# Every other row's dot product in part of the U stage: from VectorE to GpSimd and ScalarE

## The chip, the cores and the metric

The kernel runs on one core of a Trainium2 chip. The metric is the device time of one launch in microseconds. The kernel before takes 3602.06 us, the median of three runs (3597.28 to 3604.68).

## The reference, cut to what matters

Two layers, each a mixer, a cross attention to a memory and a feed-forward part. The change lies in the feed-forward part, which picks for each of 512 tokens 16 experts in each of 8 heads out of 16384 experts (128 picks a token):

```python
def peer_ffn(x, w_pq, sub_keys, expert_u, expert_v):
    q = (x @ w_pq).reshape(bsz, seq, PEER_HEADS, 2, PEER_KEY_DIM)
    scores = jnp.einsum('bshcd,hcnd->bshcn', q, sub_keys)
    top_v, top_i = lax.top_k(scores, PEER_TOPK)          # 16 of 128 keys, twice a head
    ...                                                  # 256 sums a head, best 16 of them
    def block(args):                                     # 128 tokens
        xt, it, gt = args
        h = jax.nn.gelu(jnp.einsum('ted,td->te', expert_u[it], xt))
        return jnp.einsum('te,ted->td', gt * h, expert_v[it])
```

`expert_u[it]` are rows of 1024 floats; `h` needs one dot product of such a row with the token's own vector for every pick.

## The kernel before, in words

Three of the four blocks of 128 tokens are computed densely: TensorE multiplies all 16384 expert rows with these 384 tokens, and the picks become a matrix of gates. The first block ("own" tokens, the 128 partitions) is computed sparsely: for each of its 128 picks, GpSimd gathers one row of U per partition by an indirect DMA, and VectorE forms the dot product with the token.

The U stage runs in 128 slots j, one per dense block of 128 experts. In a slot, the DMA queue of SyncE (SP) loads the block (512 KB, tile `wf`, a ring of four, L90), ScalarE (ACT) makes its high half `wh` (L97), VectorE (DVE) its low half `wl` (L103), TensorE (PE) multiplies (L126 to L128), and ScalarE writes the GELU of the result (L2029); SP stores that to `hid` (L1822). The halves made in slot j are those of block j+4: ScalarE's `hidden(j)` (L2024) first waits for PE's slot j, writes the GELU, and then waits for the load of block j+4; VectorE's split of slot j waits for ScalarE's. All queues are in program order.

Beside this VectorE chooses the picks of the three dense token blocks. The slots fall into three periods of 36 (tt = 1, 2, 3), from slot 4, 40 and 76 on: 20 "selection" slots, 4 "pick" slots, 4 that follow, and 8 "chunk" slots in which a one-hot matrix product spreads the gates. In the selection slots of tt = 2 and 3, 12 units of top-16 search are dealt over the 20 slots; in the first 16 of them SP also stores the gates of the token block before, 512 KB each (L1829). In tt = 1 the selection slots have no units.

Between these, `dots(j)` does the dot products of slot j, one instruction each (L2169): row times token, in place, with the sum into a column of `hd`. How many fall into a slot is computed from the room that the slot's other work leaves (`dots_by`); in the selection slots of tt = 2 and 3 it is one, and two in slots 56, 58, 59 and 92, 94, 95. Rows come into a ring of four, `urow`, which lies in the tile that the profile calls xT. GpSimd's loop gathers row i (L2087) when the dot product of row i-4 is done.

What follows selection is `pick(tt)`: VectorE turns the chosen lists into indices and gates in slots 60 to 63 (96 to 99). Its last step lets PE transpose them, and the chunk slots need that. A unit is a pair of searches of 128 or 112 values (L2107 to L2119), every third one with four small sums ahead (L2125).

"Block" below means one selection of units with the pick behind it. There are four, two in each of the two layers. In the profiled execution the selection slots of the first lie in 834 to 911 us, its pick in the 45 us behind; the others' selections lie in 1021 to 1099, 2613 to 2690 and 2800 to 2877 us.

Of the kernel before, what the change touches and what calls it, by code (L numbers as in the profile page):

```python
# [10 lines left out]
ACT = mybir.ActivationFunctionType  # L11
ALU = mybir.AluOpType
# [14 lines left out]
EB = PK  # L27
# [22 lines left out]
RING = 4  # L50
# [37 lines left out]
def load_tile(m, sp, src, r, k):  # L88
    sp.wait_ge(m.split_done, r * RING + k + 1)
    sp.dma_start(m.wf[:, k, :], src).then_inc(m.loaded[k], 16)  # L90
# [1596 lines left out]
R_SEL = 5  # L1687
R_CHUNK = 2
R_PICK = 1
R_TOK = R_SEL + 2 + R_CHUNK  # L1690
R_U = EB // RING
ST_N = NT - 1
R_LAST = R_U - R_PICK - ST_N * R_TOK
GR = 4
# [5 lines left out]
N_SEL = PH * TOP  # L1700
# [37 lines left out]
def dots_by(j):  # L1738

    room = [min(1.1 if storing(i) else 1.9, max(0.0, 5.6 - other_work(i))) for i in range(EB)]  # L1740
    return int(sum(room[:j]) * N_SEL / sum(room) + 0.5)


def dots_of_slot(j):

    return range(dots_by(j), dots_by(j + 1))


def experts(nc, m, a, layer):


# [7 lines left out]
    urow = m.xT[:, :, :].rearrange("p k t -> p (k t)").rearrange("p (g d) -> p g d", g=GR)  # L1759
# [6 lines left out]
    xtok = w.take([D])  # L1766
# [11 lines left out]
    own = s.take([2 * (PK + 2 * N_CAND)])  # L1778
# [12 lines left out]
    uidx, vidx, hd = s.take([N_SEL], U32), s.take([N_SEL], U32), s.take([N_SEL])  # L1791
# [13 lines left out]
    def spread_slots(tt):  # L1805
        base = (R_PICK + (tt - 1) * R_TOK + R_SEL + 2) * RING
        return range(base, base + R_CHUNK * RING)
# [4 lines left out]
    def sync(sp):  # L1812
        sp.wait_ge(m.mem_yl, KT)
        sp.dma_start(keys, a.keys[layer]).then_inc(m.keys_in, 16)
        with sp.Fori(0, R_PQ) as r:
            for k in range(RING):
                load_tile(m, sp, a.proj[layer, r * RING + (T_PQ + k)], r + R_0, k)

        def keep(j):

            sp.wait_ge(m.tile_out, N_PQ + j + 1 + 2)
            sp.dma_start(m.hid[j], gst[j % RING]).then_inc(m.g_out[j % RING], 16)  # L1822
            for tt in range(1, NT):
                c = j - spread_slots(tt).stop
                if c in range(STORES):
                    i = slice(c * EB // STORES, (c + 1) * EB // STORES)
                    sp.wait_ge(m.staged, tt * CPT + 2)
                    done = m.gates_head if tt == NT - 1 and c < HEAD else m.gates_out
                    sp.dma_start(m.gates[i, :, (tt - 1) * P:tt * P].rearrange("i j t -> j i t"), stage[:, i, :])\  # L1829
                        .then_inc(done, 16)  # L1830

        for j in range(EB):
            if j >= LATER:
                keep(j - LATER)
            load_tile(m, sp, a.experts[layer, j], R_0 + R_PQ + j // RING, j % RING)

        def block(g, k):
            load_tile(m, sp, a.experts[layer, g * RING + (EB + k)], g + (R_0 + R_PQ + R_U), k)
            sp.wait_ge(m.gw_used, g * RING + (k + 1))
            sp.dma_start(gw[:, k, 0, :], m.hid[g * RING + k]).then_inc(m.gw_in[k], 16)  # L1840
            sp.dma_start(gw[:, k, 1, :], m.gates[g * RING + k]).then_inc(m.gw_in[k], 16)

        sp.wait_ge(m.gates_out, 16 * STORES * (ST_N - 1))
        sp.wait_ge(m.gates_head, 16 * HEAD)
        for k in range(RING):
            sp.wait_ge(m.g_out[k], 16 * 2 + 1)
        for g in range(2):
            for k in range(RING):
                if EB + g * RING + k - LATER < EB:
                    keep(EB + g * RING + k - LATER)  # L1850
                block(g, k)
        sp.wait_ge(m.gates_out, 16 * (STORES * ST_N - HEAD))
        for k in range(RING):
            sp.wait_ge(m.g_out[k], 16 * R_U + 1)
        with sp.Fori(2, R_U // 2) as g:
            for k in range(RING):
                block(g, k)
        sp.wait_ge(m.dots, N_SEL)
        sp.dma_start(m.xT[:, :, :], m.xsave.rearrange("p (k t) -> p k t", k=KT)).then_inc(m.x_back, 16)
        with sp.Fori(R_U // 2, R_U) as g:  # L1860
            for k in range(RING):
                block(g, k)
        for k in range(RING):
            load_tile(m, sp, a.tiles[layer * N_PROJ + (N_PROJ + k)], R_0 + R_PQ + 2 * R_U, k)
# [132 lines left out]
    def scalar(act):  # L1997
        AF = nc.scalar.activation
# [25 lines left out]
        def hidden(j):  # L2024

            r, k = R_PQ + j // RING, j % RING
            act.wait_ge(m.tile_used, (R_0 + r) * RING + k + 1 + RING)
            act.wait_ge(m.g_out[k], 16 * (j // RING) + 1)
            AF(gst[k], B[k % 2][:, 0:ND], ACT.Gelu_apprx_tanh, scale=UNSCALE).then_inc(m.tile_out, 1)  # L2029
            split_high(m, act, r + R_0 + 1, k)  # L2030
# [11 lines left out]
        for j in range(EB):  # L2042
            for tt in range(NT):
                if j == pick_slot(tt) + 2:
                    act.wait_ge(m.best, tt + 1)
                    AF(gate, gate, ACT.Exp).then_inc(m.gate_e, 1)
                if tt and j == pick_slot(tt) + RING + TURN:
                    act.wait_ge(m.sel_turned, tt)
                    AF(firstT, B[2][:, 0:P], ACT.Copy).then_inc(m.sel_high, 1)
                    AF(secondT, B[2][:, P:2 * P], ACT.Copy).then_inc(m.sel_high, 1)  # L2050
                    AF(ghi, B[2][:, 2 * P:3 * P], ACT.Copy, scale=GS).then_inc(m.sel_high, 1)
                    if tt > 1:
                        act.wait_ge(m.gates_out, 16 * STORES * (tt - 1))
            if j == EB - 2:
                act.wait_ge(m.dots, N_SEL)
                AF(hd, hd, ACT.Gelu_apprx_tanh).then_inc(m.dots_gelu, 1)
            hidden(j)
            if j >= EB - RING + 1:
                product_high(0, j - (EB - RING + 1))
            for tt in range(1, NT):  # L2060
                slots = spread_slots(tt)
                if j in slots:
                    for c in range(CPH):
                        n = (j - slots.start) * CPH + c
                        act.wait_ge(m.spread, (tt - 1) * CPT + n + 1 + 2)
                        dst = stage.rearrange("p i t -> p t i")[:, n * TC:(n + 1) * TC, :]
                        AF(dst, m.ps[:, 4 + 2 * (n % 2):6 + 2 * (n % 2), :].rearrange("p z (t i) -> p (z t) i", i=P),  # L2067
                           ACT.Copy, scale=1 / GS).then_inc(m.staged, 1)
# [11 lines left out]
    def gpsimd(pool):  # L2080
        pool.wait_ge(m.idx_ready, 1)
        pool.wait_ge(m.x_saved, 16)
        pool.wait_ge(m.xtok_in, 1)
        for i in range(N_SEL):
            if i >= GR:
                pool.wait_ge(m.dots, i - GR + 1)
            pool.indirect_dma_start(urow[:, i % GR, :], None, a.urows,  # L2087
                                    bass.IndirectOffsetOnAxis(ap=uidx[:, i:i + 1], axis=0))\
                .then_inc(m.u_in[i % GR], 16)
        pool.wait_ge(m.gates_head, 16 * HEAD)  # L2090
        rows = a.experts.rearrange("l e p d -> (l e p) d")
        for i in range(N_SEL):
            if i >= GR:
                pool.wait_ge(m.added, i - GR + 2)
            pool.indirect_dma_start(vrow[:, i % GR, :], None, rows,  # L2095
                                    bass.IndirectOffsetOnAxis(ap=vidx[:, i:i + 1], axis=0))\
                .then_inc(m.v_in[i % GR], 16)
        ln_pool(m, pool, m.ln_ffn, par)

    def vector(dve):  # L2100
# [63 lines left out]
        def dots(j):  # L2164

            for i in dots_of_slot(j):
                row = urow[:, i % GR, :]
                dve.wait_ge(m.u_in[i % GR], layer * (16 * N_SEL // GR) + (16 * (i // GR) + 16))
                STT(row, row, 1.0, xtok, ALU.mult, ALU.mult, accum_out=hd[:, i:i + 1]).then_inc(m.dots, 1)  # L2169
# [199 lines left out]


SETUP_SEMAPHORES = "s_x s_small s_pool s_ang s_sin xh_done".split()
LATE_SEMAPHORES = "mo_half zeroed".split()


NORM_SEMAPHORES = "res_added sum centred sq var sd params out even even_out odd_out low".split()
# [2 lines left out]
def program(nc, inputs, out, depth=DEPTH):  # L2378
    with ExitStack() as ctx:
# [8 lines left out]
        m = Named()  # L2388
# [20 lines left out]
        for name in ("mix", "mem", "ffn"):  # L2409
            n = Named()  # L2410
            own = [ctx.enter_context(nc.semaphore(f"ln_{name}_{x}")) for x in NORM_SEMAPHORES]
# [31 lines left out]
        with ExitStack() as first:  # L2443
            own = [first.enter_context(nc.semaphore(name)) for name in SETUP_SEMAPHORES]
# [4 lines left out]
            setup(nc, m, a)  # L2449
            end_stage(nc, m)  # L2450
        own = [ctx.enter_context(nc.semaphore(name)) for name in LATE_SEMAPHORES]
        m.mo_half, m.zeroed = own
        nums += [s.num for s in own]
        m.sem_first, m.sem_last = min(nums), max(nums)
        assert m.sem_last - m.sem_first + 1 == len(set(nums))
# [117 lines left out]
```

## Time and profile before

| | |
|---|---|
| median of three runs | 3602.06 us |
| the profiled execution, device time | 3591.6 us |
| its span in the profile | 3589.9 us |
| PE, DVE, ACT, POOL busy | 92%, 78%, 41%, 28% |
| TensorE clock granted, mean | 0.974 |
| the page's DMA tenths in the slices of 808 to 1167 us (U stage, layer 1) | 8, 7, 9, 9 |

The profile is one execution. Busy shares are means over stages with different limits; what a microsecond of one engine is worth is read from the stage: which wait ends last there. A row of the timeline gives start, length, engine, line, operation, tiles, and in brackets the idle time of the engine before it and what ended that.

### The profile page before, as it was taken

How to read it: one execution, taken by the hardware profiler on the slowest of the kernel's cores; microseconds unless marked ns; L12 is line 12 of the kernel's file. 1: busy time of each engine (PE TensorE's matmuls, PEld its weight loads, DVE VectorE, ACT ScalarE, POOL GpSimd, SP SyncE). 2: the span in 40 equal slices, each digit the busy share in tenths (PEclk: the TensorE clock that was granted, in tenths of full speed). 3: DMA queues.
4: the chain of work that ended last, by engine and by line, in shares of the span. 5: the costliest groups of instructions: out<-in, count | busy, mean ns of one | idle time of the engine just before them, and what ended most of it. 6: DMA issues, size and time to landing. Idle time of an engine off the chain costs nothing. (4 is left out here: it accounts for less than half of the span.)

```text
span 3589.9 us, 59281 instructions
## 1 busy us (share of the span) xinstructions
PE 3299.4 (92%) x20434; PEld 1997.3 (56%) x20434; DVE 2805.6 (78%) x5304; ACT 1485.2 (41%) x2028; POOL 990.6 (28%) x754
## 2 busy tenths in 40 slices
PE   7998989989797999999889899899797979999996
PEld 3554655656464656666445455656565646566663
DVE  6776458888889688888858763588888886888887
ACT  4334434444453533333343443333534444433333
POOL 1510100332323134444324010005232231344442
PEclk9999999999899999999999999999998989999998
DMA  5102312878778799999640022229696978999995
GB/s 178 37 1 71 118 59 103 306 274 298 288 273 313 255 390 378 379 385 369 225 149 18 1 94 94 84 98 363 221 347 234 326 257 301 394 373 385 379 368 188
DMA packets 386936, 841.00 MB, mean 234 GB/s; under 512 B 33376, under 2 KB 232032, under 8 KB 386016
## 3 DMA queue, kind: packets, MB, share of 16 engines
q1 hardware_dynamic: 312480, 565.39, 44.3%
q0 software_dynamic: 73728, 268.47, 19.7%
q10 hardware_dynamic: 576, 5.37, 0.4%
q8 instruction: 64, 1.05, 0.1%
q14 instruction: 88, 0.72, 0.1%
HBM read 732.14 MB, written 106.95 MB: 234 GB/s over the span
## 5 line engine op out<-in xcount | busy, mean ns | idle before, releaser
L126 PE MATMUL ps<-xh,wh 128*128 128x384 f16 (+2 forms) x3008 | 1015.4, 338 | 92.7 <-DVEq L1209 47.3
L103 DVE SCALAR_TENSOR_TENSOR wl<-wf,wh 128x1024 f16<-128x1024 f32 x656 | 803.7, 1226 | 368.5 <-ACT wh L97 348.4
L97 ACT ACTIVATE wh<-wf 128x1024 f16<-128x1024 f32 x656 | 690.3, 1053 | 903.4 <-PE ps L1972 524.9
L127 PE MATMUL ps<-xl,wh 128*128 128x384 f16 (+2 forms) x3008 | 1014.4, 337 | 0.0
L128 PE MATMUL ps<-xh,wl 128*128 128x384 f16 (+2 forms) x3008 | 1013.3, 337 | 0.0
L1970 PE MATMUL ps<-work,wh 128*128 128x384 f16 x2048 | 667.7, 326 | 6.0 <-DVE work L2301 3.9
L1972 PE MATMUL ps<-work,wl 128*128 128x384 f16 x2048 | 667.6, 326 | 0.0
L1971 PE MATMUL ps<-work,wh 128*128 128x384 f16 x2048 | 667.6, 326 | 0.0
L2087 POOL DMA_INDIRECT xT<-urows,small x256 | 351.6, 1374 | 1031.0 <-DVE xT L2169 791.2
L2095 POOL DMA_INDIRECT work<-experts,small x256 | 441.0, 1723 | 601.0 <-DVE work L2310 591.5
L126 PEld LDWEIGHTS ps<-xh,wh 128*128 128x128 f16 x3008 | 297.3, 99 | 324.0 <-DVEq L1209 48.1
L128 PEld LDWEIGHTS ps<-xh,wl 128*128 128x128 f16 x3008 | 297.1, 99 | 224.2 <-issue 8.7
L127 PEld LDWEIGHTS ps<-xl,wh 128*128 128x128 f16 x3008 | 297.0, 99 | 216.9 <-issue 8.3
L2310 DVE SCALAR_TENSOR_TENSOR work<-work,small 128x1024 f32<-128x1024 f32 x256 | 328.8, 1284 | 97.5 <-DVE work L2301 96.8
L2169 DVE SCALAR_TENSOR_TENSOR xT<-xT,work 128x1024 f32<-128x1024 f32 x256 | 310.3, 1221 | 63.6 <-DMA xT<-urows,small 59.3
L1970 PEld LDWEIGHTS ps<-work,wh 128*128 128x128 f16 x2048 | 200.3, 98 | 142.1 <-issue 6.3
L1972 PEld LDWEIGHTS ps<-work,wl 128*128 128x128 f16 x2048 | 200.4, 98 | 132.4
L1971 PEld LDWEIGHTS ps<-work,wh 128*128 128x128 f16 x2048 | 200.4, 98 | 130.8
L2029 ACT ACTIVATE work<-ps 128x384 f32<-128x384 f32 x192 | 93.7, 488 | 326.0 <-PE ps L128 294.1
L2067 ACT ACTIVATE work<-ps 128x1024 f32<-128x1024 f32 x96 | 184.1, 2012 | 72.6 <-PE ps L1953 72.5
L1952 PE MATMUL ps<-work,sq 128*128 128x128 f16 x768 | 114.4, 238 | 83.7 <-DVE sq L2267 83.7
L1952 PEld LDWEIGHTS ps<-work,sq 128*128 128x128 f16 x768 | 102.7, 147 | 92.7 <-DVE sq L2267 90.0
(400 smaller groups left out, 3959.7 us busy)
## 6 DMA issues: line engine op xcount, KB each, us to landing
wf<-experts SPq DMA_DIRECT2D x512, 512.0 KB
wf<-proj SPq DMA_DIRECT2D x144, 512.0 KB
gates<-work SPq DMA_DIRECT2D x96, 512.0 KB
work<-hid SPq DMA_DIRECT2D x256, 192.0 KB
work<-gates SPq DMA_DIRECT2D x256, 192.0 KB
hid<-work SPq DMA_DIRECT2D x192, 192.0 KB
hid<-small SPq DMA_DIRECT2D x64, 192.0 KB
xsave<-xT ACTq DMA_DIRECT2D x2, 2048.0 KB, 6.5
```

Source lines behind the costliest of these rows:

```text
L97: m.nc.scalar.activation(m.wh[:, slot, :], m.wf[:, k, :], ACT.Copy, scale=WS).then_inc(m.high_done, 1)
L103: m.nc.vector.scalar_tensor_tensor(m.wl[:, slot, :], m.wf[:, k, :], WS, m.wh[:, slot, :], ALU.mult, ALU.subtract).then_inc(m.split_done, 1)
L126: m.nc.tensor.matmul(out, wh[:, k, :], xh[:, k, 0:n], start=(k == order[0]), stop=False)
L127: m.nc.tensor.matmul(out, wh[:, k, :], xl[:, k, 0:n], start=False, stop=False)
L128: last = m.nc.tensor.matmul(out, wl[:, k, :], xh[:, k, 0:n], start=False, stop=(k == order[-1]))
L1970: MM(out, m.wh[:, k, c], ph[:, k, :], start=first, stop=False)
L1971: MM(out, m.wh[:, k, c], pl[:, k, :], start=False, stop=False)
L1972: done = MM(out, m.wl[:, k, c], ph[:, k, :], start=False, stop=last)
L2087: pool.indirect_dma_start(urow[:, i % GR, :], None, a.urows, bass.IndirectOffsetOnAxis(ap=uidx[:, i:i + 1], axis=0))\
L2095: pool.indirect_dma_start(vrow[:, i % GR, :], None, rows, bass.IndirectOffsetOnAxis(ap=vidx[:, i:i + 1], axis=0))\
L2169: STT(row, row, 1.0, xtok, ALU.mult, ALU.mult, accum_out=hd[:, i:i + 1]).then_inc(m.dots, 1)
L2310: STT(acc, row, wd[:, bass.ds(i, 1)], acc, ALU.mult, ALU.add).then_inc(m.added, 1)
```

## The change

Ten selection slots of every block (the odd ones: 41, 43, ... 59 and 77, 79, ... 95) give up their first dot product, 20 rows a layer, 40 in all. Such a row is multiplied with the token on GpSimd, in place, after the gather two rows later has been issued and its own row has landed. ScalarE then sums it with a copy that accumulates, after `hidden` of the slot after. The gather that reuses the place in the ring waits for ScalarE's semaphore instead of VectorE's. The rows are 45, 47, ... 59, 62, 65 and 81, 83, ... 95, 98, 101. In slots 59 and 95, which have two rows, the second stays on VectorE.

```diff
+ASIDE = {dots_of_slot(j).start: j for j in range((R_PICK + R_TOK) * RING, EB - R_LAST * RING)
+         if (j - R_PICK * RING) % (R_TOK * RING) < R_SEL * RING and j % 2 and dots_of_slot(j)}
+def done_aside(i):
+    return sum(x <= i for x in ASIDE)
...
             if j == EB - 2:
-                act.wait_ge(m.dots, N_SEL)
+                act.wait_ge(m.dots, N_SEL - len(ASIDE))
                 AF(hd, hd, ACT.Gelu_apprx_tanh).then_inc(m.dots_gelu, 1)
             hidden(j)
+            for i, at in ASIDE.items():
+                if at + 1 == j:
+                    act.wait_ge(m.row_product, done_aside(i))
+                    AF(urow[:, i % GR, :], urow[:, i % GR, :], ACT.Copy, accum_out=hd[:, i:i + 1]).then_inc(m.dots_aside, 1)
...
             if i >= GR:
-                pool.wait_ge(m.dots, i - GR + 1)
+                if i - GR in ASIDE:
+                    pool.wait_ge(m.dots_aside, done_aside(i - GR))
+                else:
+                    pool.wait_ge(m.dots, i - GR + 1 - done_aside(i - GR))
             pool.indirect_dma_start(urow[:, i % GR, :], None, a.urows,
                                     bass.IndirectOffsetOnAxis(ap=uidx[:, i:i + 1], axis=0))\
                 .then_inc(m.u_in[i % GR], 16)
+            if i - 2 in ASIDE:
+                row = urow[:, (i - 2) % GR, :]
+                pool.wait_ge(m.u_in[(i - 2) % GR], layer * (16 * N_SEL // GR) + (16 * ((i - 2) // GR) + 16))
+                nc.gpsimd.tensor_tensor(row, row, xtok, ALU.mult).then_inc(m.row_product, 1)
...
             for i in dots_of_slot(j):
+                if i in ASIDE:
+                    continue
```

SP's wait ahead of the restore of xT counts both semaphores; two semaphores are new.

GpSimd's order in the U stage, before: 128 gathers in a row, then those of V.

```order
L2087 DMA xT<-urows,small 128x1024 x128
L2095 DMA work<-experts,small 128x1024 x128
```

After, from the start of the stage:

```order
L2105 DMA xT<-urows,small 128x1024 x48
L2110 ISA
L2111 TENSOR_TENSOR xT<-xT,work 128x1024
L2105 DMA xT<-urows,small 128x1024 x2
L2111 TENSOR_TENSOR xT<-xT,work 128x1024
L2105 DMA xT<-urows,small 128x1024 x2
L2110 REGISTER_ALU
L2111 TENSOR_TENSOR xT<-xT,work 128x1024
L2105 DMA xT<-urows,small 128x1024 x2
L2111 TENSOR_TENSOR xT<-xT,work 128x1024
L2105 DMA xT<-urows,small 128x1024 x2
```

Each multiplication of 128x1024 stands behind the gather two rows later and ahead of all gathers after that.

VectorE's order at the end of slot 59 (and 95), up to the pick: the last searches of the unit, the slot's dot products, the pick's first instructions. Before, with rows 65 and 66 as the `x2`:

```order
L2112 MATCH_REPLACE small<-small 128x112
L2116 MAX small<-small 128x8 x2
L2119 MAX_INDEX small<-small 128x8 x2
L2169 SCALAR_TENSOR_TENSOR xT,small<-xT,work 128x1024 x2
L2221 TENSOR_TENSOR rs<-small 128x128
L2224 CAST small<-small 128x256
```

After:

```order
L2134 MATCH_REPLACE small<-small 128x112
L2138 MAX small<-small 128x8 x2
L2141 MAX_INDEX small<-small 128x8 x2
L2193 SCALAR_TENSOR_TENSOR xT,small<-xT,work 128x1024
L2245 TENSOR_TENSOR rs<-small 128x128
L2248 CAST small<-small 128x256
```

Row 65 is gone from VectorE's queue, and the pick begins one instruction earlier.

ScalarE's order around the pick's exponential (slots 58 to 62), after; before, it is the same without the L2072 rows, with L2029 for L2040 and L2046 for L2057:

```order
L2040 ACTIVATE work<-ps 128x384
L97 ACTIVATE wh<-wf 128x1024
L2072 ACTIVATE xT,small<-xT 128x1024
L2040 ACTIVATE work<-ps 128x384
L97 ACTIVATE wh<-wf 128x1024
L2040 ACTIVATE work<-ps 128x384
L97 ACTIVATE wh<-wf 128x1024
L2072 ACTIVATE xT,small<-xT 128x1024
L2040 ACTIVATE small<-ps 128x384
L97 ACTIVATE wh<-wf 128x1024
L2057 ACT_TABLE_LOAD
```

The accumulating copy stands behind the split of an even slot and needs no table load of its own.

## Rows read from the trace of the kernel before

**Rows 1.** The page's groups: line engine op, tiles xcount | busy, mean ns | idle before.

```profile
L103 DVE SCALAR_TENSOR_TENSOR wl<-wf,wh 128x1024 f16<-128x1024 f32 x656 | 803.7, 1226 | 368.5 <-ACT wh L97 348.4
L2169 DVE SCALAR_TENSOR_TENSOR xT<-xT,work 128x1024 f32<-128x1024 f32 x256 | 310.3, 1221 | 63.6 <-DMA xT<-urows,small 59.3
```

**Rows 2.** Windows: slots 40 to 59, then slots 60 to 68.

```profile
core 0: us, PE busy (x) PEld busy (x) DVE busy (x) ACT busy (x) POOL busy (x), PEclk, DMA share, GB/s
834.00:911.00 77.00, 76.67 (x472) 45.96 (x470) 68.55 (x229) 26.53 (x38) 26.92 (x18) 1.00 1.06 380
911.00:956.00 45.00, 35.62 (x195) 19.96 (x195) 40.54 (x91) 17.42 (x26) 20.79 (x14) 0.92 0.88 318
```

**Rows 3.** Groups of VectorE in 834 to 911 us: the split.

```profile
L103 DVE SCALAR_TENSOR_TENSOR wl<-wf,wh 128x1024 f16<-128x1024 f32 x19 | 23.2, 1222 | 12.4 <-ACT wh L97 12.4
```

**Rows 4.** Groups of ScalarE in 834 to 911 us: its split.

```profile
L97 ACT ACTIVATE wh<-wf 128x1024 f16<-128x1024 f32 x19 | 20.0, 1052 | 24.8 <-DMA wf<-experts 24.8
```

**Rows 5.** Timeline of VectorE, splits of slots 51, 53, 56, 57, 58.

```profile
879.39 1.22 DVE L103 SCALAR_TENSOR_TENSOR wl<-wf,wh 128x1024 f16<-128x1024 f32 x1 [1.60 <-ACT wh L97]
...
888.40 1.22 DVE L103 SCALAR_TENSOR_TENSOR wl<-wf,wh 128x1024 f16<-128x1024 f32 x1 [1.89 <-ACT wh L97]
...
901.73 1.23 DVE L103 SCALAR_TENSOR_TENSOR wl<-wf,wh 128x1024 f16<-128x1024 f32 x1 [0.99 <-ACT wh L97]
...
907.72 1.22 DVE L103 SCALAR_TENSOR_TENSOR wl<-wf,wh 128x1024 f16<-128x1024 f32 x1
908.86 1.22 DVE L2169 SCALAR_TENSOR_TENSOR xT<-xT,work 128x1024 f32<-128x1024 f32 x1
...
910.92 1.22 DVE L103 SCALAR_TENSOR_TENSOR wl<-wf,wh 128x1024 f16<-128x1024 f32 x1 [0.83 <-ACT wh L97]
```

**Rows 6.** Timeline of ScalarE, the split of slot 58.

```profile
909.83 1.06 ACT L97 ACTIVATE wh<-wf 128x1024 f16<-128x1024 f32 x1 [4.16 <-DMA wf<-experts]
```

**Rows 7.** Timeline of VectorE, slot 59 and the start of the pick.

```profile
916.82 1.22 DVE L103 SCALAR_TENSOR_TENSOR wl<-wf,wh 128x1024 f16<-128x1024 f32 x1
917.96 0.59 DVE L2125 TENSOR_TENSOR small<-small 128x64 f32<-128x64 f32 x4
...
920.89 1.23 DVE L2169 SCALAR_TENSOR_TENSOR xT<-xT,work 128x1024 f32<-128x1024 f32 x1
...
922.04 1.22 DVE L2169 SCALAR_TENSOR_TENSOR xT<-xT,work 128x1024 f32<-128x1024 f32 x1
923.19 0.08 DVE L2169 DVE_READ_ACCUMULATOR xT<-xT,work 128x1 f32 x1
```

**Rows 8.** Timeline of GpSimd: the gathers of rows 64 to 67.

```profile
906.93 1.68 POOL L2087 DMA_INDIRECT xT<-urows,small  x1 [4.99 <-DVE xT L2169]
908.91 1.98 POOL L2087 DMA_INDIRECT xT<-urows,small  x1 [0.30 <-issue]
911.19 1.76 POOL L2087 DMA_INDIRECT xT<-urows,small  x1 [0.30 <-issue]
916.03 1.68 POOL L2087 DMA_INDIRECT xT<-urows,small  x1 [3.08 <-DVE xT L2169]
```

**Rows 9.** Timeline of GpSimd, the gather of row 76.

```profile
946.17 1.68 POOL L2087 DMA_INDIRECT xT<-urows,small  x1 [2.25 <-DVE xT L2169]
```

**Rows 10.** Timeline of VectorE, row 76's dot product.

```profile
955.36 1.22 DVE L2169 SCALAR_TENSOR_TENSOR xT<-xT,work 128x1024 f32<-128x1024 f32 x1 [3.75 <-DMA xT<-urows,small]
```

**Rows 11.** Timeline of GpSimd in the mixer: elementwise products and sums.

```profile
147.39 1.07 POOL L1184 TENSOR_TENSOR small<-rs,small 128x512 f32<-128x512 f32 x1
148.54 1.40 POOL L1185 TENSOR_TENSOR xh<-xh,small 128x512 f32<-128x512 f32 x1
```

**Rows 12.** Timeline of VectorE beside rows 11.

```profile
147.71 2.57 DVE L1201 TENSOR_TENSOR work<-work,before 128x128 f32<-128x128 f32 x4
...
152.36 0.28 DVE L1207 TENSOR_TENSOR work<-work 128x128 f32<-128x128 f32 x1
```

**Rows 13.** Groups of ScalarE by form: the read of an accumulator.

```profile
L1051 ACT ACTIVATION_READ_ACCUMULATOR work<-ps,small 128x1 f32 x48 | 9.2, 193 | 0.0
```

More of the change, by code:

```diff
@@ L1857, in sync @@
                 block(g, k)
-        sp.wait_ge(m.dots, N_SEL)
+        sp.wait_ge(m.dots, N_SEL - len(ASIDE))
+        sp.wait_ge(m.dots_aside, len(ASIDE))
         sp.dma_start(m.xT[:, :, :], m.xsave.rearrange("p (k t) -> p k t", k=KT)).then_inc(m.x_back, 16)
@@ L2371 @@
 SETUP_SEMAPHORES = "s_x s_small s_pool s_ang s_sin xh_done".split()
-LATE_SEMAPHORES = "mo_half zeroed".split()
+LATE_SEMAPHORES = "mo_half zeroed row_product dots_aside".split()
 NORM_SEMAPHORES = "res_added sum centred sq var sd params out even even_out odd_out low".split()
@@ L2451, in program @@
         own = [ctx.enter_context(nc.semaphore(name)) for name in LATE_SEMAPHORES]
-        m.mo_half, m.zeroed = own
+        m.mo_half, m.zeroed, m.row_product, m.dots_aside = own
         nums += [s.num for s in own]
```

## Prediction

> **What bounds the kernel now.** I read the page's groups first. They say what the change touches: a dot product on VectorE, line 2169, is 1.22 us long and there are 256 of them, 310 us of the span [rows 1]. Forty leave VectorE. At full price that would be 49 us, and the question is how much of VectorE's time decides anything where they stood.
>
> The windows come next. In slots 40 to 59 of a block the TensorE is busy 76.7 of 77 us, VectorE 68.6 of 77, and the DMA share is 1.06 at 380 GB/s: TensorE and the DMA engines are full, VectorE is not. In the stretch behind, the pick, TensorE falls to 35.6 of 45 us and VectorE is busy 40.5 of 45: there VectorE is what everybody waits for [rows 2]. So the change acts in a stretch in which VectorE is not the first limit, just ahead of one in which it is.
>
> Then the waits of the first stretch. VectorE idles 12.4 of the 77 us ahead of its splits, all of it for ScalarE's half [rows 3], and ScalarE idles 24.8 us ahead of its own, all of it for the load of `wf` [rows 4]. The timeline places them. Early in the stretch VectorE waits because it is ahead of TensorE. From slot 51 on TensorE is no longer the reason: VectorE's splits wait 1.60, 1.89, 0.99 and 0.83 us in slots 51, 53, 56 and 58 [rows 5], and the last of these follows a split of ScalarE that had stood 4.16 us for the load of its block [rows 6]. The gate stores, the loads and the gathers together fill the DMA engines until then. After slot 58 VectorE doesn't wait for ScalarE again before the pick: its split of slot 59 at 916.82 follows the one of slot 58 by its own work, and the pick begins at 923.19 [rows 5, 7]. From there every microsecond of VectorE's is one of the kernel's, in each of the four blocks.
>
> **The change, part by part.** *Dot products taken off VectorE.* Back to back one costs the distance from its start to the next start: 922.04 less 920.89 is 1.15 us [rows 7] (the 1.22 us overlap the next instruction a little). Nine of a block's ten stand ahead of the last wait, at 910.92. The ninth of them, row 62, ran from 908.86, in the gap-free piece just ahead of that wait [rows 5]. Taking these away makes the waits longer by what they cost: VectorE comes earlier to a half that isn't there, since the load that ScalarE waits for was issued by SP in the order of a full DMA queue. Value 0; the load hides it. What it would be worth if the loads came earlier too is a rival below. The tenth, row 65 in slot 59 (95), stands behind the last wait and ahead of the pick. It is worth the whole 1.15 us.
>
> *The multiplication on GpSimd.* Before has none of 128x1024. The nearest row is a product of 128x512 that took 1.07 us with nothing in its way [rows 11]; twice that is 2.15 us. What matters is what it does to VectorE. Beside a GpSimd product of 128x512 that runs from 148.54 for 1.40 us, four VectorE products of 128x128 take 2.57 us, where one alone takes 0.28 [rows 11, 12]: four would be 1.1, so 1.4 us were spent standing. A VectorE instruction that reads two SBUF tiles stands while GpSimd's product runs, and the splits and dot products are of this kind. That gives bounds for each multiplication: 0 where VectorE is in its searches, which read one tile, or waits anyhow; 2.15 us where the multiplication starts just ahead of a split or a dot product.
>
> The Trainium skill has a rule for it (SBUF — State Buffer, Who interferes with whom): a VectorE instruction with two SBUF inputs and a GpSimd instruction that reads SBUF exclude each other for the whole instruction, and whoever starts first blocks the other. The trace agrees: 1.4 us of standing beside a product of 1.40 us [rows 11, 12].
>
> Where do they start? I follow block 1. The gather of row 64 is issued at 906.93 for 1.68 us [rows 8], so row 62's multiplication could start at 908.6. VectorE is in the split of slot 57 until 908.9 [rows 5]; after it it has nothing to do before 910.92. The multiplication fills 908.9 to 911.1 and holds the split of slot 58 by 0.2 us. Row 65's needs its row: the gather, at 908.91 before [rows 8], now waits for the multiplication ahead and goes at 911.1. From release to use a gather takes 9.2 us at worst (946.17 to 955.36, a dot product that stood 3.75 us for it [rows 9, 10]); I take 7.6, since that row stood in the fullest stretch and here the stores have just ended; row 65 then lands at 918.7. The multiplication then runs to 920.9, under the searches, which in slot 59 run from 918.55 (917.96 and the four sums' 0.59) to 920.89 [rows 7]. VectorE has nothing to lose there. Row 66's gather moves by 1.7 us, from 911.19 [rows 8] to 912.9, lands at about 920.5 and is used at 921: about 0.05 us, which I count as nothing. Sum of a block: -1.15 + 0.2 = -0.95, rounded to -0.9 for row 66's margin. Were the multiplication of row 65 a little earlier, it would start behind the split of slot 59, at 918.0, hold the four sums, and cost 2.15: +1.2 for the block instead of -0.9. That and the same at slot 58 are the bounds.
>
> *The accumulating copy on ScalarE.* A copy of 128x1024 is 1.05 us (its split [rows 4]) and the read of the sum 0.19 [rows 13]: 1.25 us, ten times a block, 12.5 us on an engine that idles 24.8 us for loads in the same stretch [rows 4]. Behind a waiting copy stand ScalarE's next GELU and the next split. The last one is the tight one: row 65's waits for the multiplication until 920.9 and ends at 922.2, ahead of slot 61's GELU. TensorE's slot 63 waits for that bank, but VectorE's pick doesn't: it has its own work until the split of slot 61. Value 0, with up to 1 us a block if TensorE should then be late for the transposes.
>
> *The new waits on GpSimd.* Gathers 49, 51, ... wait for ScalarE's copy instead of VectorE's dot product. Both come about one slot after the row's own, so they move by 1 to 2 us. A gather has lead: row 66's, issued at 911.19, is used at 922.04, 10.9 us later [rows 7, 8], against the 9.2 of the slowest [rows 9, 10]. Value 0.
>
> Sum: 4 x -0.9 = -3.6 us. Against the profiled execution, 3591.6 us (span 3589.9 and 1.7 around it), that is 3588.0. The profiled execution is 10.5 us under the median of the runs, so the same step from 3602.06 gives 3598.5.
>
> **The rivals.** *A: the earlier dot products count too.* If the halves in slots 51 to 58 came late because VectorE was late, taking work off it would pull the loads forward. Then six dot products a block count, those of slots 49 to 59: 6 x 1.15 x 4 = 27.6 us, 3574.5. For it: a load waits until VectorE has split the block before it in the ring. Against it: the DMA share of 1.06 over the whole stretch [rows 2], and ScalarE's 4.16 us for a load [rows 6]. A part of it, 8 to 15 us, is likelier than the whole.
>
> *B: slower, by the multiplications that hold VectorE behind its last wait.* The place is slots 58 and 59 (94, 95). If row 62's multiplication starts just ahead of the split of slot 58 it costs 2.15 us, since the 1.15 saved was lost in the wait; if row 65's starts ahead of the sums or of row 66's dot product, the block loses 2.15 - 1.15 = 1.0 more. Together 3.1 us a block, 12.6 us in all: 3614.7. With one of the two the block ends at +1.0 to +1.2 in place of -0.9, 4 to 5 us in all, 3606 to 3607, which no measurement here tells from nothing; it takes both. It decides from the point at which the multiplication starts 1 us later (row 62) or 0.7 us earlier (row 65) than I reckon, which is little; and gathers vary by more than that. Against it: both pieces have free room, 2 us of waiting and 2.3 us of searches. Ahead of slot 58 the same standing, at most 10 x (2.15 - 1.15) = 10 us a block, is under the 12.4 us that VectorE idles [rows 3].
>
> The Trainium skill speaks against the change (GPSIMD Engine Reference, Engine selection): element-wise work on two inputs belongs on VectorE, GpSimd being about half as fast. Here 2.15 against 1.15 us. By that rule alone all forty would cost 1.0 us each, 40 us; the idle time of rows 3 says most of it isn't felt.
>
> *C: nothing arrives.* Gain and standing cancel; 3602, within the forecast's own bounds.
>
> **How the numbers follow.** A measurement here tells 0.2%, 7.2 us, from no change. My forecast with C: 0.62. A: 0.19. B: 0.19. Of A nearly all is over 7.2 us: faster 0.18. Of B I give two thirds to both holds together: slower 0.13. The rest is same, 0.69. The range goes from 3587, which takes in the forecast and the near part of A, to 3609, which takes in B with one of its holds in every block and both in some.
>
> **What would show it.** Right: in the profile after, the wait ahead of the split of slot 58 has grown from 0.83 to about 2 us (less what the multiplication holds), VectorE's total in that line's waits has grown by 8 to 12 us a block, and from the start of slot 58's split to the pick's first instruction it is 11.1 to 11.4 us where it was 12.3 (910.92 to 923.19). The GpSimd multiplication takes 2.1 us alone and more where it meets a split. Wrong, toward A: the splits of slots 51 to 58 come earlier against TensorE. Wrong, toward B: splits or dot products in slots 58 and 59 of 2 to 3.3 us instead of 1.22. Wrong altogether: a multiplication of over 4 us, which would make ScalarE's copies late and TensorE wait for its banks.

## The result: slower by 0.36%, and what the profile shows

| | before | after |
|---|---|---|
| median of 12 runs | 3599.57 us | 3610.26 us |
| ratio, 95% interval | | 1.0036 [1.0023, 1.0049] |
| span of the profiled execution | 3589.9 us | 3618.8 us |

The ratio is 13 us [8, 18]; the two medians alone lie 10.7 us apart, inside that interval. The profiled execution of after is the slowest of its twelve. Of the 28.9 us between the two spans 12.4 lie outside the U stages (4.85 ahead of the first, 7.6 between the two), which the change doesn't touch, so the spans aren't compared here, only stretches.

The page's groups after, for [rows 1] and the new lines (busy, mean ns of one | idle before):

```profile
L103 DVE SCALAR_TENSOR_TENSOR wl<-wf,wh 128x1024 f16<-128x1024 f32 x656 | 823.3, 1257 | 379.9 <-ACT wh L97 366.1
L2193 DVE SCALAR_TENSOR_TENSOR xT<-xT,work 128x1024 f32<-128x1024 f32 x216 | 269.0, 1255 | 65.9 <-DMA xT<-urows,small 62.1
...
L2111 POOL TENSOR_TENSOR xT<-xT,work 128x1024 f32<-128x1024 f32 x40 | 97.7, 2441 | 8.0 <-DMA xT<-urows,small 7.4
```

VectorE's dot products fell from 310.3 to 269.0 us. Its splits, of which none was added, grew from 803.7 to 823.3 us: they are held while a multiplication runs on GpSimd. The prediction had foreseen holds of this kind, up to 10 us a block, as hidden by waits. What it hadn't foreseen is seen in GpSimd's timeline ahead of the first selection (start, length, idle before):

```profile
782.79 1.15 POOL L2105 DMA_INDIRECT xT<-urows,small  x1 [1.73 <-DVE xT L2193]
784.84 2.92 POOL L2111 TENSOR_TENSOR xT<-xT,work 128x1024 f32<-128x1024 f32 x1 [0.91 <-DMA xT<-urows,small]
```

The gather at 782.79 is row 47's. It is the last one before the ring stands still until slot 40 (the next gather is at 844.82), and it is released by a dot product of slot 31. Row 45's multiplication stands right behind it. So it runs not in the selection slots but between VectorE's splits of slots 31 and 32, in the chunk slots of the period before. VectorE there, after:

```profile
784.25 0.68 DVE L2291 TENSOR_TENSOR sq<-work,rs 128x1024 f16<-128x1024 f16 x1
784.85 0.68 DVE L2287 TENSOR_TENSOR work<-iota_rep,rs 128x1024 f16<-128x1024 f16 x1
785.45 2.85 DVE L2288 TENSOR_TENSOR work<-iota_two,rs 128x1024 f16<-128x1024 f16 x1
788.23 0.68 DVE L2290 TENSOR_TENSOR sq<-work,rs 128x1024 f16<-128x1024 f16 x1
...
797.90 1.23 DVE L103 SCALAR_TENSOR_TENSOR wl<-wf,wh 128x1024 f16<-128x1024 f32 x1 [2.44 <-ACT wh L97]
```

One of VectorE's products for the one-hot matrices, 0.68 us long in its neighbours, takes 2.85: it is held 2.17 us. There VectorE works without a pause and TensorE waits for it, so nothing hides the hold. The same stands at 974.02 (row 81, between the splits of slots 67 and 68), 2581.34 and 2770.00: four holds, 2.85 or 2.86 us each. The same stretch before, from the same product to the same split (9.85 us, where after it is 12.45):

```profile
779.97 0.68 DVE L2264 TENSOR_TENSOR work<-iota_two,rs 128x1024 f16<-128x1024 f16 x1
...
789.82 1.23 DVE L103 SCALAR_TENSOR_TENSOR wl<-wf,wh 128x1024 f16<-128x1024 f32 x1 [2.02 <-ACT wh L97]
```

From the split of slot 31 to that of slot 32, and from that of slot 67 to that of slot 68, it is 7.17 or 7.18 us before and 9.35 after, in both layers. A whole period from slot 0 to 40, GELU to GELU, is 195.10 and 195.44 us before (layers 1 and 2) and 198.25 and 198.59 after; from slot 40 to 76 187.13 and 186.91, and 190.21 and 189.94. That is 3.0 to 3.2 us four times, 12.4 us: the size of the loss. Single periods scatter, though: in the kernels of this case that have no hold there, 0 to 40 takes 194.4 to 195.9 us (198.9 once) and 40 to 76 takes 184.5 to 187.1. So the 3.1 is good to about 1 us, and what supports it is that it is alike four times and that the measured ratio agrees.

**The other 0.9 us of each.** A hold is 2.17 and costs 3.1. The split behind it waits longer too, 2.44 us against 2.02, and in slot 69 3.41 against 2.55. It waits for ScalarE's half, ScalarE waits for TensorE's slot, and TensorE is at its lower clock for longer. Windows before, then after (start and end of the window, length, PE busy and count, PEld, DVE, ACT, POOL, granted clock, DMA share, GB/s), in block 1 (slots 68 and 69):

```profile
971.00:972.00 1.00, 1.00 (x5) 0.49 (x4) 1.00 (x3) 1.00 (x1) 0.00 (x0) 0.50 0.00 0
972.00:973.00 1.00, 1.00 (x6) 0.52 (x5) 1.00 (x3) 0.46 (x1) 0.00 (x0) 0.70 0.00 0
973.00:974.00 1.00, 1.00 (x8) 0.59 (x6) 1.00 (x3) 0.00 (x0) 0.00 (x0) 1.00 0.00 0
```

```profile
981.00:982.00 1.00, 1.00 (x4) 0.44 (x3) 1.00 (x3) 1.00 (x1) 0.00 (x0) 0.50 0.00 0
982.00:983.00 1.00, 1.00 (x4) 0.44 (x3) 1.00 (x3) 0.66 (x1) 0.00 (x0) 0.50 0.00 0
983.00:984.00 1.00, 1.00 (x5) 0.46 (x4) 1.00 (x3) 0.00 (x0) 0.00 (x0) 0.50 0.00 0
984.00:985.00 1.00, 1.00 (x6) 0.56 (x5) 0.64 (x2) 0.00 (x0) 0.00 (x0) 0.73 0.00 0
985.00:986.00 1.00, 1.00 (x8) 0.60 (x7) 0.00 (x0) 0.00 (x0) 0.00 (x0) 1.00 0.00 0
```

And what TensorE did ahead of that, before and after: its first products of a chunk wait for VectorE.

```profile
966.15 0.32 PE L1952 MATMUL ps<-work,sq 128*128 128x128 f16 x1 [11.32 <-DVE sq L2267]
968.56 0.33 PE L1952 MATMUL ps<-work,sq 128*128 128x128 f16 x1 [0.49 <-DVE sq L2267]
```

```profile
974.15 0.33 PE L1963 MATMUL ps<-work,sq 128*128 128x128 f16 x1 [13.39 <-DVE sq L2291]
978.74 0.32 PE L1963 MATMUL ps<-work,sq 128*128 128x128 f16 x1 [2.66 <-DVE sq L2291]
```

The hold turns a pause of 0.49 us between two chunks into one of 2.66. The granted clock is 0.50 (1.2 GHz of 2.4) through that pause in both. It rises in 972 to 973 before and in 984 to 985 after. In the windows at 0.50 only 4 or 5 matmuls fall into a microsecond, where 8 do at full clock. The stretch at 0.50 is 13.7 us long at all four places before, and 17.1 or 20.5 after. Experiment 2 below holds VectorE at three of the four places: 17.1 to 20.5 us there, 13.7 at the fourth. In experiment 1, with no hold, it is 10.2 to 13.7. Over the four places the split's wait grew by 0.42, 0.86, 0.66 and 1.12 us, 0.77 on average, most of the 0.9. That wait varies in kernels without a hold as well (1.3 to 2.7 us), so the 0.77 is no constant, and no run takes the clock's part away by itself: that it is the reason of the 0.9 us is argued from these rows.

### The profile page after: what moved, and what is told of

Same layout as the page of the kernel before. It is cut to its first block and busy times, and to the rows that moved or that the text cites. A ratio compares the mean times of both kernels' runs of the same rounds, so it can differ in the third digit from the quotient of the medians.

```text
span 3618.8 us, 59349 instructions
## 1 busy us (share of the span) xinstructions
PE 3310.0 (91%) x20434; PEld 1999.7 (55%) x20434; DVE 2814.5 (78%) x5224; ACT 1526.1 (42%) x2108; POOL 1078.5 (30%) x794
## 3 DMA queue, kind: packets, MB, share of 16 engines
q0 software_dynamic: 73728, 268.47, 19.6%
q8 instruction: 64, 1.05, 0.1%
## 5 line engine op out<-in xcount | busy, mean ns | idle before, releaser
L103 DVE SCALAR_TENSOR_TENSOR wl<-wf,wh 128x1024 f16<-128x1024 f32 x656 | 823.3, 1257 | 379.9 <-ACT wh L97 366.1
L2105 POOL DMA_INDIRECT xT<-urows,small x256 | 342.9, 1340 | 952.8 <-DVE xT L2193 648.8
L2193 DVE SCALAR_TENSOR_TENSOR xT<-xT,work 128x1024 f32<-128x1024 f32 x216 | 269.0, 1255 | 65.9 <-DMA xT<-urows,small 62.1
L2040 ACT ACTIVATE work<-ps 128x384 f32<-128x384 f32 x192 | 93.7, 488 | 312.8 <-PE ps L128 297.8
```

Source lines behind the costliest of these rows:

```text
L103: m.nc.vector.scalar_tensor_tensor(m.wl[:, slot, :], m.wf[:, k, :], WS, m.wh[:, slot, :], ALU.mult, ALU.subtract).then_inc(m.split_done, 1)
L2105: pool.indirect_dma_start(urow[:, i % GR, :], None, a.urows, bass.IndirectOffsetOnAxis(ap=uidx[:, i:i + 1], axis=0))\
```

## Experiments

All are timed against the kernel before on the same chip. Medians are of 11 or 12 runs, of 6 in experiment 2 and of 5 in experiment 8; before has 29.

**1. Rows 45 and 81 back on VectorE.** The other 36 rows stay moved.

```diff
+for i in (45, 81):
+    ASIDE.pop(i)
```

> Rows 45 and 81 go back to VectorE; the other 18 of a layer stay on GpSimd and ScalarE. Theory 1 (the first multiplication of each block runs in the chunk slots of the period before, where it holds VectorE by 2.2 us, and each such hold costs 3.1 us, four in all): the whole loss goes, ratio to before 0.999 to 1.001. Theory 2 (the loss is made in slots 56 to 60 and 92 to 97, by multiplications that hold a split or a dot product just ahead of the pick): the loss stays, 1.003 to 1.004. Theory 3 (late gathers or ScalarE's copies): the loss falls by a tenth at most.

Measured: 3596.01 us, ratio 0.9997 [0.9984, 1.0009]. The whole loss is gone. No product in the chunk slots is held, slots 67 to 68 are 7.17 us again. What the 36 others do on the way is large and costs nothing that the interval shows (it is about 4.5 us wide to each side):

```profile
L103 DVE SCALAR_TENSOR_TENSOR wl<-wf,wh 128x1024 f16<-128x1024 f32 x656 | 825.7, 1261 | 362.1 <-ACT wh L97 348.1
```

Its splits are held for 22 us in all (825.7 against 803.7 in [rows 1]), more than the four bad holds together (8.7). That VectorE would have waited for a load in those slots anyway is argued from [rows 3] and from this ratio, not shown slot by slot.

**2. Only rows 45 and 81 moved.**

```diff
+ASIDE = {i: ASIDE[i] for i in (45, 81)}
```

> Only rows 45 and 81 go to GpSimd and ScalarE, two a layer. Theory 1: four holds of VectorE at the start of chunk slots and four dot products off VectorE where it idles anyhow: the whole loss with a tenth of the moves, 12 us, ratio 1.003 to 1.004. Theories 2 and 3: no change, 1.000.

Measured: 3608.63, 1.0033 [1.0021, 1.0045]. A tenth of the moves makes the whole loss. In its profiled execution three of the four places show the hold (783.30, 973.68 and 2761.51, 2.86 or 2.87 us). At the fourth GpSimd didn't get in:

```profile
2573.50 0.68 DVE L2292 TENSOR_TENSOR sq<-work,rs 128x1024 f16<-128x1024 f16 x1
...
2573.51 9.48 POOL L2113 TENSOR_TENSOR xT<-xT,work 128x1024 f32<-128x1024 f32 x1 [2.13 <-DMA xT<-urows,small]
```

It took 9.48 us, VectorE's two-tile instructions followed each other without a gap meanwhile at their usual 0.68 and 1.22, and that period is 195.03 us, no longer than before. Had the other executions three holds as well, each would cost 4.0 us and not 3.0; only one was profiled. Why GpSimd stayed out is open. It started 0.01 us behind the start of a VectorE product and got in only when VectorE paused, at 2580.73. At the other 23 products on GpSimd in chunk slots (after and experiments 2, 6, 7 and 8) VectorE's instructions followed each other just as closely. Those started from 0.04 us ahead of a VectorE instruction to well inside one, got in behind it, and held the next.

**3. Rows 45 and 81 multiplied one gather later**, behind gathers 48 and 84, which wait for a dot product of slot 40 (76): the same work, moved past the chunk slots.

```diff
-            if i - 2 in ASIDE:
-                row = urow[:, (i - 2) % GR, :]
+            for r in (i - 2, i - 3):
+                if r in ASIDE and i - r == (3 if r in (45, 81) else 2):
+                    row = urow[:, r % GR, :]
```

> All 20 rows a layer stay on GpSimd and ScalarE, but rows 45 and 81 are multiplied one gather later, behind that of row 48 (84), which waits for VectorE's dot product in slot 40 (76): past the chunk slots. Theory 1: no VectorE instruction of over 1.3 us in slots 31 to 33 and 67 to 69, and the ratio is 0.999 to 1.001. Theory 2: 1.003 to 1.004.

Measured: 3601.24, 1.0013 [1.0003, 1.0023]. The multiplication now runs at 837.35 in 2.35 us, and the chunk slots are free (7.17 us). Two thirds of the loss is gone, not all. Where the other 4.7 us lie is open. From the split of slot 40 to that of slot 60 a block takes 93.1 us on average, 92.1 before and 91.8 in experiment 1, and the splits' total is 842.8 us, the largest of all kernels. But on to the split of slot 69 it is 142.3 us, 142.6 before: the profiled execution, 3599.03 us, shows no loss from slot 40 to slot 69. That more splits are held where it counts isn't shown.

**4. The forty dot products gone altogether**, rows still gathered.

```diff
-            if i - 2 in ASIDE:
...
-                nc.gpsimd.tensor_tensor(row, row, xtok, ALU.mult).then_inc(m.row_product, 1)
...
-                    AF(urow[:, i % GR, :], urow[:, i % GR, :], ACT.Copy, accum_out=hd[:, i:i + 1]).then_inc(m.dots_aside, 1)
...
+                    nc.gpsimd.tensor_tensor(hd[:, i - GR:i - GR + 1], xtok[:, 0:1], xtok[:, 0:1], ALU.subtract)\
+                        .then_inc(m.row_product, 1)
```

> The 40 dot products are left out (their sums are put to zero by a product of one column on GpSimd); all rows are still gathered, at the same places of GpSimd's queue. It shows what taking them off VectorE is worth when nothing is paid for it. My forecast's step (nine of ten stand in front of a wait for a load, one is worth 1.15 us): 4.6 us, ratio 0.9987. The rival of the forecast, that six a block count: 27.6 us, 0.992.

Measured: 3597.06, 0.9997 [0.9982, 1.0013]. This is the most that moving these rows could bring with the rest of the order as it is, and it is not told from zero; 27.6 us is out of the question. Where the time went:

```profile
L103 DVE SCALAR_TENSOR_TENSOR wl<-wf,wh 128x1024 f16<-128x1024 f32 x656 | 804.6, 1228 | 411.4 <-ACT wh L97 397.3
```

43 us more waiting ahead of the splits than in [rows 1], for 40 times 1.15 us of work removed. In one place the step is seen clean: from the split of slot 58 to that of slot 60 all four blocks take 13.87 us, where before they took 14.94. Row 65 is worth 1.07 us there. Its four blocks' 4.3 us lie inside the interval, so whether they reach the end isn't settled.

**5. Is VectorE's time in the pick worth its length?** The kernel before, with three dot products of the pick (slots 61, 62, 65) done in slot 40 instead, and the same 36 slots later.

```diff
+PER_SLOT = [dots_by(j + 1) - dots_by(j) for j in range(EB)]
+for base in (40, 76):
+    for at in (21, 22, 25):
...
+        PER_SLOT[base + at] -= 1
+        PER_SLOT[base] += 1
```

> The kernel before, all dot products on VectorE, but three of each block stand in slot 40 (76) in place of slots 61, 62 and 65 (97, 98 and 101): four rows are gathered by then, and VectorE idles 4.9 us in that slot. If VectorE's work from the pick on is the kernel's time, as the forecast said, 3 x 1.15 us a block go: 10 to 14 us, ratio 0.996 to 0.997. If the waits for gathered rows in slots 65 and 66 or the loads take it back: 0.999 to 1.001.

Measured: 3596.07, 0.9993 [0.9984, 1.0003]: at most 6 us. Means over the four blocks, from split to split:

| slots | before | experiment 5 |
|---|---|---|
| 40 to 60 | 92.1 | 96.8 |
| 60 to 66 | 29.7 | 23.4 |
| 66 to 69 | 20.8 | 21.6 |

The pick got 6.3 us shorter, more than the 3.45 taken out: VectorE's waits for rows there, 1.5 to 3.8 us a block before, went with them. But the front took 4.7 back. VectorE's waits there had room for only part of three more: the dot product first waits for its row, the splits come late, and with them the loads. ScalarE's split of slot 48, before and in experiment 5 (what counts is the wait; the starts belong to two executions):

```profile
864.29 1.05 ACT L97 ACTIVATE wh<-wf 128x1024 f16<-128x1024 f32 x1
```

```profile
872.84 1.06 ACT L97 ACTIVATE wh<-wf 128x1024 f16<-128x1024 f32 x1 [3.87 <-DMA wf<-experts]
```

Before, none of ScalarE's splits of slots 40 to 49 waits for a load, in any block. In experiment 5 those of slots 45 to 49 do in all four, and from slot 40 to 59 these waits add up to 41.6 to 42.1 us a block, before 23.9 to 26.2.

A stretch in which removing VectorE's work brings nothing (experiment 4) still charges for work added to it.

**6 to 8. The dose.** All three as experiment 2, and only the multiplication of rows 45 and 81 differs: 512 of the 1024 columns, the product done twice, or a product with a constant, which reads one tile.

```diff
-                nc.gpsimd.tensor_tensor(row, row, xtok, ALU.mult).then_inc(m.row_product, 1)
+                nc.gpsimd.tensor_tensor(row[:, 0:D // 2], row[:, 0:D // 2], xtok[:, 0:D // 2], ALU.mult).then_inc(m.row_product, 1)
```

> As e2, but the multiplication covers 512 of the 1024 columns (the other half stays unmultiplied). Theory 1: the hold is half, 1.1 us, and the loss 4 to 7 us: ratio 1.001 to 1.002. If the loss hangs on the wait or the copy and not on the length: as e2, 1.0033.

```diff
+                nc.gpsimd.tensor_tensor(row, row, xtok, ALU.mult).then_inc(m.row_product, 1)
+                pool.wait_ge(m.row_product, 2 * done_aside(i - 2) - 1)
                 nc.gpsimd.tensor_tensor(row, row, xtok, ALU.mult).then_inc(m.row_product, 1)
```

> As e2, but the row is multiplied twice, the second after the first has ended (so the sum is another). Theory 1: two holds of 2.2 us in the chunk slots, loss 20 to 25 us, ratio 1.006 to 1.007. If the loss does not hang on the multiplication's length: 1.0033.

```diff
+                nc.gpsimd.tensor_tensor(hd[:, i - 2:i - 1], xtok[:, 0:1], xtok[:, 0:1], ALU.subtract)
+                nc.gpsimd.tensor_scalar(row, row, 2.0, None, ALU.mult).then_inc(m.row_product, 1)
```

> As e2 (rows 45 and 81 alone), but GpSimd multiplies the row by two instead of by the token: one tile read, not two (the dot product is not computed; a product of one column goes ahead). If VectorE is held for as long as GpSimd's instruction reads, whatever it reads, the loss is that of e2 scaled by this instruction's length: at 1.0 us 1.0014, at 2.2 us 1.003. If only two-tile instructions of GpSimd hold VectorE: 1.000.

GpSimd and the VectorE instruction that it holds, experiment 7 first, then 8:

```profile
781.97 1.70 POOL L2113 TENSOR_TENSOR xT<-xT,work 128x512 f32<-128x512 f32 x1 [0.44 <-DMA xT<-urows,small]
...
782.44 1.78 DVE L2289 TENSOR_TENSOR work<-iota_rep,rs 128x1024 f16<-128x1024 f16 x1
```

```profile
778.70 2.45 POOL L2113 TENSOR_TENSOR xT<-xT,work 128x1024 f32<-128x1024 f32 x1 [0.80 <-DMA xT<-urows,small]
781.22 2.67 POOL L2115 TENSOR_TENSOR xT<-xT,work 128x1024 f32<-128x1024 f32 x1
...
778.81 2.88 DVE L2291 TENSOR_TENSOR work<-iota_rep,rs 128x1024 f16<-128x1024 f16 x1
781.62 2.83 DVE L2292 TENSOR_TENSOR work<-iota_two,rs 128x1024 f16<-128x1024 f16 x1
```

and experiment 6:

```profile
778.26 3.22 POOL L2114 TENSOR_SCALAR xT<-xT 128x1024 f32<-128x1024 f32 x1
...
778.76 1.52 DVE L2293 TENSOR_TENSOR sq<-work,rs 128x1024 f16<-128x1024 f16 x1
780.20 0.68 DVE L2294 TENSOR_TENSOR sq<-work,rs 128x1024 f16<-128x1024 f16 x1
```

| | held at each place, us | ratio | loss over four, us |
|---|---|---|---|
| one tile read (6) | 0.84 | 1.0019 [1.0009, 1.0028] | 1.7 |
| half (7) | 1.1 | 1.0020 [1.0010, 1.0029] | 1.8 |
| whole (2) | 2.2 | 1.0033 [1.0021, 1.0045] | 3.0 |
| double (8) | 4.3 | 1.0062 [1.0049, 1.0075] | 5.6 |

(The last column is the ratio less 1, times 3597 us, by four; its intervals are about 0.9 to 1.2 us wide to each side.) The loss rises with the hold and is 0.7 to 1.3 us above it everywhere, which fits the time at the lower clock but, with these intervals, doesn't measure it. With experiment 1, in which the loss is gone, and experiment 2, in which it is all there, this leaves the holds of rows 45 and 81 as its cause. Experiment 6 was thought to decide whether an instruction that reads one tile holds VectorE too: it does, but for 0.84 us of its 3.22, and VectorE's next product, at 780.20, runs freely although the profile has GpSimd's instruction end at 781.48. (GpSimd's record starts 0.5 us ahead of the held product, while VectorE's product before it is still running, so the hold ended about 1.3 us behind that start. The place at 2760.77 holds a split.) In experiment 2's row the 2.2 stands at three of the four places.

## Why the prediction was wrong

Forecast 3598.5 us with a range to 3609, measured 3610.26 in a comparison that puts it 13 us above the kernel before: the sign was wrong.

- **The step that failed** is "Where do they start? I follow block 1": it looked at slots 57 to 60 and took the other multiplications as lying in selection slots. Nine rows of a block were valued at "0; the load hides it". For eight that holds (experiment 1). The first of each block, row 45 or 81, is issued behind gather 47 or 83, and what releases that gather is a dot product of slot 31 or 67. The order shown ahead of the prediction had it: the first multiplication stands after 48 gathers, and a ring of four puts gather 47 at row 43's dot product. The missing term is 4 x 3.1 = +12.4 us: the term "0 where VectorE is in its searches ... or waits anyhow" was applied to a multiplication that meets neither.
- **The mechanism was right.** A VectorE instruction with two SBUF tiles stands while GpSimd's product runs, and the bound given for it, "2.15 us where the multiplication starts just ahead", is the 2.17 measured. That they agree so well is in part luck: the bound took the hold to be the product's length, and GpSimd's product of 128x1024 takes 2.35 us alone (the median of 40 is 2.37) against the 2.15 estimated from [rows 11]. The reading behind the rule was loose as well. Apart, the four products of [rows 12] take 0.89, 0.28, 1.35 and 0.28 us, so the standing is two holds, 0.61 us beside the GpSimd product at 147.39 and 1.07 beside the one at 148.54, and not 1.4 beside one of 1.40. This is what the Trainium skill states (SBUF — State Buffer, Who interferes with whom); these runs agree for two-tile products. For experiment 6 they differ from "for the whole instruction": the hold ended about 1.3 us into a record of 3.22.
- **Block 1's timing was right, its margin not.** Row 62's multiplication was placed at 908.9; after runs 8 us later there (the 4.85 us by which its U stage starts late, and the 3.1 of one hold), and it starts at 917.16, so 909.2. It holds the split of slot 58 not by 0.2 but by 1.28 us:

```profile
918.27 2.50 DVE L103 SCALAR_TENSOR_TENSOR wl<-wf,wh 128x1024 f16<-128x1024 f32 x1 [0.80 <-ACT wh L97]
...
1116.75 2.74 DVE L2147 TENSOR_TENSOR small<-small 128x64 f32<-128x64 f32 x4
```

  The wait ahead of that split was to grow from 0.83 to about 2 us. In blocks 1 and 3 it is 0.80 and 1.18, with the split held behind it; in blocks 2 and 4, where nothing holds the split, it grew from 0.65 and 0.64 to 2.45 and 2.73. In the second block it is rival B's other place: the four sums of slot 95 take 2.74 us instead of 0.59. So each block shows one of B's two holds (split in 1 and 3, sums in 2 and 4), and from the split of slot 58 to that of slot 60 they take 15.2 and 16.0 us (before 14.94) instead of the 13.9 of experiment 4. Against before that is 0.3 and 1.1 us a block, 2.7 in all, where the rival's "With one of the two" gave 4 to 5. Experiment 1, which keeps these rows moved, doesn't tell that from zero.
- **The signs of being right.** From the start of slot 58's split to the pick's first instruction it was to be 11.1 to 11.4 us instead of 12.27; it is 12.5 to 13.3 in after, and 11.12 or 11.13 in experiment 4, where nothing is paid. VectorE's waits ahead of its splits were to grow by 8 to 12 us a block; they grew by 11.4 in all (368.5 to 379.9), as the held splits took 19.6.
- **Row 65's 1.15 us** is 1.07 where it can be seen alone (experiment 4). That from the pick on "every microsecond of VectorE's is one of the kernel's" was too strong: experiment 5 took 6.3 us out of the pick, but it had to be paid ahead of it, and no run here isolates what a microsecond of the pick is worth.
- **The copy on ScalarE** is 1.05 and 0.19 us, as estimated. It made ScalarE wait 24.6 us for GpSimd in six places around the starts of the picks, up to 6.64 at a time; experiment 1 keeps these copies and its ratio isn't told from 1.
- **Rival A** (27.6 us faster) falls with experiment 4. **Rival B** had the right sign and the right mechanism and priced the total at 3614.7, 12.6 us above 3602.06, close to the 13 measured. That is luck: its own place gave 2.7 us, and the loss was made in another.

What stays open: from slot 76 to 112 the profiled execution of after takes 188.84 and 188.72 us, before 185.75 and 187.50, with no hold in its chunk slots. The other kernels' single executions range from 184.8 to 188.8 there, so this isn't told from scatter.

## What to carry over

When work moves to an engine that was idle, list every place at which it will run, from the event that releases each, and not from the loop that it is written in: the first instance of a periodic move can stand ahead of the idle gap, in the stage before, as it did here. Holds of 22 us in all cost nothing measurable in the 36 other moves, and one of 2 us cost 3 in each of the four places where the held engine was the bound. A stretch in which removed work brings nothing isn't one to which work can be added for nothing.

## What the hardware showed beyond what was expected

- GpSimd can be kept waiting as well: its product of 2.35 us took 9.48 while VectorE's two-tile instructions ran without a gap, and VectorE lost nothing (1 of 24 multiplications in chunk slots; the other 23 got in behind the VectorE instruction then running).
- A GpSimd product with a constant (128x1024, a record of 3.22 us in all four instances, each begun while a VectorE instruction was running) held a VectorE product of two tiles for 0.84 us and the split at 2760.77 by as much. The product of two tiles on GpSimd, 2.35 us, held one for 2.17.
- Where a hold turned TensorE's pause of 0.49 us into one of 2.66, the stretch at 1.2 GHz was 17.1 or 20.5 us long instead of 13.7, and VectorE's next wait was 0.4 to 1.1 us longer.
